# Expert weight loads: 28 converted blocks issued by SyncE on its own DMA queue

## The chip, the cores and the metric

The kernel runs as one program on the 8 cores of one Trainium2 chip. The time is device time in microseconds (us) of the slowest core. Cores 0 to 3 are one die, 4 to 7 the other. Each core has TensorE (PE), VectorE (DVE), ScalarE (ACT), GpSimd (POOL) and SyncE (SP), and 16 DMA engines. GpSimd's DMAs run on queue q0 ("software_dynamic"), SyncE's on queue q1 ("hardware_dynamic").

## What is computed

One layer of a diffusion backbone: a token mixer (retention heads and latent attention, one output projection), a residual and a norm, then a hierarchical mixture of gated MLP experts, a second residual and norm. The change is in the expert part:

```python
def hier_moe(x, w_group, b_group, w_route, b_route, w_gate, w_up, w_down):
    # 4 groups, top-1 group; 8 experts per group, top-2 of them; weight = p(group) * softmax
    ...
    for gi in range(N_GROUPS):
        hid = silu(einsum('td,edf->tef', t, w_gate[gi])) * einsum('td,edf->tef', t, w_up[gi])
        y = y + einsum('tef,efd->td', hid * gate[:, gi, :, None], w_down[gi])
```

There are 32 experts. Each has three float32 weights of 2048 x 512 (gate, up) or 512 x 2048 (down). The output is the latent stream, 4 x 2048 tokens of 2048. Each core has 1024 of these tokens.

## The kernel before

A core keeps its 1024 tokens and passes all 32 experts over them. Every token has two experts, so a core has 2048 (token, expert) pairs. They are sorted into tiles of 128 pairs: one tile for each expert, and 15 overflow tiles for experts with more than 128 pairs. `tile_order` (L35) interleaves them: experts 0, 1, overflow 0, experts 2, 3, overflow 1, and so on, 47 tiles; overflow 14 stands behind expert 29, and experts 30 and 31 come last. An overflow tile that no expert needs still runs on every engine; its weight loads are indirect DMAs whose indices are out of bounds, so that they move nothing.

A tile has three weight units, gate, up and down, so there are 141 units, numbered u = 3n + kind. A unit is 2 MB of bfloat16 in SBUF: 128 partitions with a row of 16 KB each. The five buffers `ring0` to `ring4` (L343) hold them, unit u in ring[u % 5]. The load of unit u waits until TensorE has finished with unit u - 5 (L477 to L479).

There are three sorts of load. `load_static` (L474) of most units reads 4 MB of float32 from the weights and converts on the way (L485). For the 28 units in `CAST` (L46) it reads `ewc` (L483), a copy in DRAM that is bfloat16 already and that the kernel makes earlier in the run (`cast`, L403); such a load reads 2 MB. They are the three units of experts 3, 7, 11, 13, 15, 19, 23, 27 and 31, and the gate unit of expert 21. `load_over` (L487) is the indirect load of an overflow tile (L492).

All of them are issued by GpSimd in `pool_program`, on one queue, in the order of the loop at L537: for tile n, load gate, load up, gather of the tokens of tile n + 1 (`xg`, L507), scatter of the results of tile n - 2 (`y2d`, L514), load down. So a row of GpSimd's queue stands in the order in which TensorE will need it. SyncE, in this stage, only waits at L604 for the last `up` unit, to load the second norm's weights after it (L606, L607) and then the results (L615).

TensorE, for tile n (L1095 to L1122): 16 matmuls for gate (L1100), 16 for up (L1106), the transposes of the next tile's tokens (L1091), the transposes of the hidden values (L1112), 16 matmuls for down (L1121). Ahead of gate, up and down it waits for the unit's semaphore (`unit`, L1076). ScalarE applies silu (L1432), VectorE multiplies (L2052) and scales the results (L2063). After the last scatter the results are read back and normed (L2066 on).

Of the kernel before, what the change touches and what calls it, by code (L numbers as in the profile page):

```python
# [31 lines left out]
NTILE = 32 + NOVER  # L32


def tile_order():  # L35


    order = []
    for x in range(32):
        order.append(("expert", x))  # L40
        if x % 2 == 1 and x < 2 * NOVER:
            order.append(("over", x // 2))
    return order


CAST = [(x, kind) for x in (3, 7, 11, 15, 19, 23, 27, 31, 13) for kind in range(3)] + [(21, 0)]  # L46
SEQ = tile_order()
SLOT = [x if what == "expert" else 32 + x for what, x in SEQ]

class Count:
# [8 lines left out]
    def up(self, sem, *event, by=1):  # L61
        self.value[sem] = self.value.get(sem, 0) + by
        self.at_event[(sem,) + event] = self.value[sem]
        return by

    def at(self, sem, *event):
        if self.known is None:
            return 1
        return self.known[(sem,) + event]
# [68 lines left out]
def program(known):  # L138
    nc = bass.Bass("TRN2", target_bir_lowering=False)
    C = Count(known)  # L140
# [36 lines left out]
    out = nc.dram_tensor("out", [NTOK, D], F32, kind="ExternalOutput")  # L177
    h2d = nc.dram_tensor("h2d", [NTOK, D], BF16, kind="Internal")
    ewc = nc.dram_tensor("ewc", [len(CAST) * 128, 8192], BF16, kind="Internal")
# [5 lines left out]
    def tile(name, kb, shape, dt=BF16, parts=128):  # L185
        t = nc.alloc_sbuf_tensor_at(name, [parts] + list(shape), dt, offset=base + int(kb * 1024))
        width[t.name] = int(np.prod(shape))
        return t

    def view(t, off, dims, parts=128):  # L190
        return bass.AP(t, off, [[width[t.name], parts]] + [list(d) for d in dims])
# [151 lines left out]
    ring = [tile("ring%d" % i, kb, [16, 512]) for i, kb in enumerate((73, 89, 155, 139, 41))]  # L343
# [11 lines left out]
    with st:  # L355
# [3 lines left out]
        def pview(b, off, dims, parts=128):  # L359
            return bass.AP(ps[b], off, [[512, parts]] + [list(d) for d in dims])  # L360

        names = ["pe", "act", "dve", "pool"]
        names += ["d_ident", "d_tb", "d_small", "d_cT", "d_LG", "d_rr", "d_rmw", "d_rmo", "d_gw", "d_wc", "d_kv", "d_qg", "d_wcq",
                  "d_wqr", "d_wqn", "d_wkv", "d_G1", "d_G2", "d_L1", "d_L2", "d_wr", "d_brt", "d_wk0", "d_wk1", "d_wv0", "d_wv1"]
        names += ["d_wada%d" % i for i in range(4)] + ["d_xt%d" % i for i in range(8)] + ["d_xo0", "d_xo1", "d_late0", "d_late1", "d_wo0", "d_wo1", "d_xr0", "d_xr1",
                  "d_out", "d_h2_0", "d_h2_1", "d_h2_2", "d_y0", "d_y1", "d_xg0", "d_xg1", "d_cast"]
        names += ["d_ring%d" % i for i in range(5)] + ["d_yy%d" % i for i in range(8)]
        S = {n: st.enter_context(nc.semaphore("s_" + n)) for n in names}
        at, up = C.at, C.up

        def laid_out(w, block, width):

            return bass.AP(w, block * 128 * width, [[width, 128], [1, width]])

        def row(t, width):
            return view(t, 0, [[1, width]])
# [9 lines left out]
        def pool_program(e):  # L386
# [80 lines left out]
            for cb in range(4):  # L467
                e.wait_ge(S["pe"], at("pe", "late", 14 + cb) if cb < 2 else at("pe", "F", cb - 2, 7))
                s = "d_wo%d" % (cb % 2)
# [4 lines left out]
            def load_static(n, kind, x):  # L474
                u = 3 * n + kind
                r, s = u % 5, "d_ring%d" % (u % 5)
                if u >= 5:  # L477
                    n2, k2 = divmod(u - 5, 3)
                    e.wait_ge(S["pe"], at("pe", ("gate", "up", "down")[k2], n2) if k2 < 2 else at("pe", "down", 4 * n2 + 3))  # L479
                if (x, kind) in CAST:  # L480
                    if (x, kind) == CAST[0]:
                        e.wait_ge(S["d_cast"], C.now("d_cast"))
                    e.dma_start(out=row(ring[r], 8192), in_=laid_out(ewc, CAST.index((x, kind)), 8192)).then_inc(S[s], up(s, "unit", u, by=16))  # L483
                    return
                e.dma_start(out=row(ring[r], 8192), in_=laid_out(ew[KINDS[kind]], x, 8192)).then_inc(S[s], up(s, "unit", u, by=16))  # L485

            def load_over(n, kind, j):  # L487
                u = 3 * n + kind
                r, s = u % 5, "d_ring%d" % (u % 5)
                n2, k2 = divmod(u - 5, 3)  # L490
                e.wait_ge(S["pe"], at("pe", ("gate", "up", "down")[k2], n2) if k2 < 2 else at("pe", "down", 4 * n2 + 3))
                e.indirect_dma_start(out=view(ring[r], 0, [[1, 8192]]), out_offset=None, in_=bass.AP(ew[KINDS[kind]], 0, [[8192, 4096], [1, 8192]]),  # L492
                                     in_offset=bass.IndirectOffsetOnAxis(ap=OIX[:, j:j + 1], axis=0), bounds_check=last_row, oob_is_err=False
                                     ).then_inc(S[s], up(s, "unit", u, by=16))

            def load(n, kind):
                what, x = SEQ[n]
                if what == "expert":
                    load_static(n, kind, x)
                else:  # L500
                    load_over(n, kind, x)
# [17 lines left out]
            for i in range(2):  # L519
                e.memset(xg[i][:, :], 0.0).then_inc(S["pool"], up("pool", "xg0", i))  # L520
            e.wait_ge(S["pe"], at("pe", "F", 3, 7))
            load(0, 0)
            load(0, 1)
            load(0, 2)
            e.wait_ge(S["dve"], at("dve", "h1b", 7))
            e.wait_ge(S["act"], at("act", "h2sq", 7))
# [29 lines left out]
        def sync_program(e):  # L556
# [8 lines left out]
            for i, (blk, src, t, j) in enumerate(A_TILES[:10]):  # L565
                if i >= 8:
                    e.wait_ge(S["act"], at("act", "xn", i - 8))
                s = "d_xt%d" % (i % 8)
# [4 lines left out]
            for t in range(8):  # L573
                if t >= 2:
                    e.wait_ge(S["act"], at("act", "xno", t - 2))
                s = "d_xo%d" % (t % 2)
# [13 lines left out]
            for n in range(32):  # L590
# [5 lines left out]
                s = "d_xr%d" % (n % 2)  # L596
# [4 lines left out]
            for t in range(8):  # L601
                e.wait_ge(S["act"], at("act", "h2n", t))
                e.dma_start(out=h2d.ap()[t * 128:(t + 1) * 128, :], in_=nb[t % 3][:, :]).then_inc(S["d_h2_%d" % (t % 3)], up("d_h2_%d" % (t % 3), "h2", t, by=16))
            e.wait_ge(S["pe"], at("pe", "up", NTILE - 1))  # L604
            e.wait_ge(S["pe"], at("pe", "down", 4 * NTILE - 1))
            e.dma_start(out=L2W[:, :], in_=bass.AP(ln2_w, 0, [[0, 128], [1, 2048]])).then_inc(S["d_L2"], 16)  # L606
# [3 lines left out]
            for t in range(8):  # L610
                for c in range(2):
                    s = "d_yy%d" % (4 * c + t % 4)
# [5 lines left out]
        def tensor_program(e):  # L618
# [83 lines left out]
            for what in "kv":  # L702
                s = "d_w%s1" % what
# [29 lines left out]
            for blk, (src, t0, nt) in enumerate(A_BLOCKS):  # L733
                for j in range(nt):
                    i = A_FIRST[blk] + j
# [287 lines left out]
            for cb in range(4):  # L1023
                e.wait_ge(S["d_wo%d" % (cb % 2)], at("d_wo%d" % (cb % 2), "wo", cb))
                for t in range(8):
                    n = cb * 8 + t
# [48 lines left out]

            def unit(n, kind):  # L1076
                u = 3 * n + kind
                s = "d_ring%d" % (u % 5)
                e.wait_ge(S[s], at(s, "unit", u))
                return u % 5  # L1080

# [13 lines left out]
            for n in range(NTILE):  # L1095
                e.wait_ge(S["act"], at("act", "xgT", n))
                e.wait_ge(S["dve"], at("dve", "xgT", n))
                r = unit(n, 0)
                for kc in range(16):
                    m = e.matmul(ps[2][:, :], lhsT=xgT[n % 2][:, kc, :], rhs=ring[r][:, kc, :], start=(kc == 0), stop=(kc == 15))  # L1100
                m.then_inc(S["pe"], up("pe", "gate", n))
                r = unit(n, 1)
                if n:
                    e.wait_ge(S["dve"], at("dve", "hid", n - 1))
                for kc in range(16):
                    m = e.matmul(ps[3][:, :], lhsT=xgT[n % 2][:, kc, :], rhs=ring[r][:, kc, :], start=(kc == 0), stop=(kc == 15))  # L1106
                m.then_inc(S["pe"], up("pe", "up", n))
                if n + 1 < NTILE:
                    token_transposes(n + 1)
                e.wait_ge(S["dve"], at("dve", "hid", n))  # L1110
                for fc in range(4):
                    m = e.transpose(psb[4][:, fc * 128:(fc + 1) * 128], hid[n % 2][:, fc * 128:(fc + 1) * 128], ident[:, :])  # L1112
                m.then_inc(S["pe"], up("pe", "hidT", n))
                r = unit(n, 2)
                e.wait_ge(S["dve"], at("dve", "hidT", n))
                for nb_ in range(4):
                    q = n * 4 + nb_
                    if q >= 3:
                        e.wait_ge(S["dve"], at("dve", "y", q - 3))
                    for fc in range(4):  # L1120
                        m = e.matmul(ps[5 + q % 3][:, :], lhsT=hidT[n % 2][:, fc, :], rhs=view(ring[r], fc * 2048 + nb_ * 512, [[1, 512]]), start=(fc == 0), stop=(fc == 3))  # L1121
                    m.then_inc(S["pe"], up("pe", "down", q))  # L1122
# [968 lines left out]
        with nc.Block() as block:  # L2091
            @block.gpsimd
            def _(e):
                pool_program(e)

            @block.sync
            def _(e):
                sync_program(e)

            @block.tensor  # L2100
            def _(e):
                tensor_program(e)

            @block.scalar
            def _(e):
                scalar_program(e)

            @block.vector
            def _(e):
                vector_program(e)  # L2110
# [3 lines left out]
def build():  # L2114
    table = program(None)[1]
    return program(table)[0]
# [145 lines left out]
```

## Time and profile before

| | us |
|---|---|
| median of 3 runs | 2670.93 |
| lowest and highest run | 2656.18, 2703.33 |
| the profiled execution | 2669.39 |
| its span on the slowest core, core 4 | 2667.8 |

The profile shows core 4. The experts' stage runs there from about 1410 us to 2558 us, and what follows up to 2668 us is the second norm. A "packet" of the DMA views is one row moved by one of the 16 DMA engines, for a weight unit one partition's row of 16 KB, so that each engine moves 8 of a unit's 128 rows. Sizes and GB/s are counted by what is written, so that a converting load reads twice of it. "To landing" is the time from a DMA's issue until its semaphore is complete.

### The profile page before, as it was taken

The page shows a single profiled execution, that of the slowest core. Times are in us where ns is not written, and L with a number is a line of the kernel's source. Part 1 is how long each engine was busy: PE and PEld are TensorE (multiplying, and loading weights), DVE is VectorE, ACT ScalarE, POOL GpSimd, SP SyncE. Part 2 cuts the span into 40 slices and gives each one's busy share as a digit, 9 for nine tenths or more (in the row PEclk, how much of TensorE's full clock was granted, in tenths as well). Part 3 has the DMA queues.
Part 4 walks back from the last instruction along what each step waited for, and adds up shares of the span by engine and source line. Part 5 has one row for each costly group of instructions (what it writes and reads, how often), then busy time and mean ns, then how long its engine had stood idle before and what let it go on. Part 6 is the DMA issues. An engine that isn't in the chain of part 4 may idle for free.

```text
span 2667.8 us, 30028 instructions; the slowest of 8 cores (2587.9 to 2667.8 us)
## 1 busy us (share of the span) xinstructions
PE 1681.2 (63%) x9424; PEld 819.2 (31%) x9564; DVE 1131.4 (42%) x2401; ACT 758.4 (28%) x1593; POOL 255.6 (10%) x332
## 2 busy tenths in 40 slices
PE   1259977787777888889526435646664746565620
PEld 1224453334433443334223212313331323222210
DVE  4343523455546777775853212312231323122248
ACT  3413524344444555530341101111111111111113
POOL 0000000000001000000002111212211212111100
PEclk9569988899999999999757777878887878788765
DMA  8999899998899999965657999999999999999974
GB/s 216 174 184 129 146 157 114 134 119 118 123 116 164 136 148 140 148 147 134 114 147 135 232 174 167 216 177 214 228 213 173 219 186 223 166 242 177 212 289 203
DMA packets 58552, 457.15 MB, mean 171 GB/s; under 512 B 20512, under 2 KB 20512, under 8 KB 28448
## 3 DMA queue, kind: packets, MB, share of 16 engines
q0 software_dynamic: 45008, 396.20, 83.8%
q1 hardware_dynamic: 13392, 59.02, 6.6%
q8 instruction: 83, 1.36, 0.2%
q14 instruction: 69, 0.57, 0.1%
HBM read 909.48 MB, written 120.59 MB: 386 GB/s over the span
## 4 chain that ended last, share of the span: by engine, by line
PE 35%; DMA 33%; DVE 14%; issue 7%; ACT 5%; another core or an unknown queue 4%; DVEq 1%; SPq 0%; POOL 0%; ACTq 0%; POOLq 0%
DMA ring<-ewc 11%; PE ps L652 8%; DMA ring<-ew_gate 7%; PE ps L1106 5%; PE ps L1121 4%; DMA ring<-ew_down,oix 4%; PE ps L1039 3%; PE ps L1100 3%; DMA wada<-w_ada 2%; DVE rec L1825 2%; PE ps L1003 2%; PE ps L987 2%; DMA ring<-ew_up 2%; DMA wkvD<-w_own 2%
## 5 line engine op out<-in xcount | busy, mean ns | idle before, releaser
L1106 PE MATMUL ps<-ring,xgT 128*128 128x512 bf16 x752 | 231.1, 476 | 178.6 <-DMA ring<-ew_up 140.6
L1121 PE MATMUL ps<-ring,hidT 128*128 128x512 bf16 x705 | 201.2, 449 | 214.2 <-DMA ring<-ew_down 168.8
L2052 DVE TENSOR_TENSOR hid<-ps,sgt 128x512 bf16<-128x512 f32 x47 | 32.5, 691 | 633.8 <-PE ps L1106 633.8
L1424 ACT ACTIVATE xgT<-ps,modsT 128x128 bf16<-128x128 bf16 x376 | 136.2, 467 | 418.6 <-PE ps L1091 418.6
L1100 PE MATMUL ps<-ring,xgT 128*128 128x512 bf16 x751 | 189.5, 411 | 74.2 <-DMA ring<-ew_gate 46.3
L2063 DVE SCALAR_TENSOR_TENSOR yt<-ps,gsl,G 128x512 f32<-128x512 f32 x188 | 136.5, 746 | 202.6 <-PE ps L1121 198.2
L1378 ACT ACTIVATE pt<-ps 128x512 bf16<-128x512 f32 x288 | 165.4, 599 | 147.6 <-PE ps L987 123.6
L1432 ACT ACTIVATE sgt<-ps 128x512 f32<-128x512 f32 x47 | 28.1, 597 | 575.8 <-PE ps L1100 575.7
L1106 PEld LDWEIGHTS ps<-ring,xgT 128*128 128x128 bf16 x752 | 85.9, 117 | 321.4 <-issue 275.3
L1121 PEld LDWEIGHTS ps<-ring,hidT 128*128 128x128 bf16 x752 | 79.9, 112 | 320.4 <-issue 273.3
L1100 PEld LDWEIGHTS ps<-ring,xgT 128*128 128x128 bf16 x752 | 77.0, 104 | 181.7 <-issue 108.8
L652 PE MATMUL ps<-wkvD,xm_own 128*128 128x512 bf16 x499 | 123.3, 405 | 11.7 <-DMA wkvD<-w_own 9.0
L1843 DVE TENSOR_TENSOR sumd<-sumd,pt 128x512 f32<-128x512 f32 x176 | 121.8, 692 | 19.6 <-DVE sumd L1843 0.9
L986 PE MATMUL ps<-qnh,knh 128*128 128x512 bf16 x266 | 103.3, 388 | 33.3 <-DVE qnh L1808 16.5
L652 PE MATMUL ps<-wqg,xm_own 128*128 128x512 bf16 x496 | 123.0, 400 | 1.0 <-issue 0.2
L1039 PE MATMUL ps<-wo,mixT 128*128 128x512 bf16 x502 | 112.1, 384 | 5.6 <-DVE mixT L1828 5.1
L987 PE MATMUL ps<-qrT,kpeT 128*128 128x512 bf16 x279 | 109.5, 393 | 6.1 <-ACT pt L1378 3.2
L1003 PE MATMUL ps<-pt,vh 128*128 128x512 bf16 x288 | 110.7, 393 | 1.1 <-ACT pt L1378 0.8
L2043 DVE TENSOR_SCALAR xgT<-ps,modsT 128x128 bf16<-128x128 bf16 x376 | 98.5, 333 | 0.2 <-DVE gsl L2037 0.2
L1488 DVE TENSOR_TENSOR t1D<-ps,rr 128x256 f32<-128x256 f32 x64 | 27.2, 424 | 158.0 <-ACT vt L1261 90.9
L626 PE MATMUL ps<-sTb,wada 128*128 128x2 bf16 x512 | 15.7, 165 | 105.7 <-DMA wada<-w_ada 105.7
L652 PEld LDWEIGHTS ps<-wkvD,xm_own 128*128 128x128 bf16 x512 | 51.7, 104 | 72.4 <-issue 25.7
(380 smaller groups left out, 2631.4 us busy)
## 6 DMA issues: line engine op xcount, KB each, us to landing
ring<-ewc POOLq DMA_DIRECT2D x28, 2048.0 KB, 37.1
ring<-ew_up POOLq DMA_DIRECT2D x23, 2048.0 KB, 23.8
ring<-ew_down POOLq DMA_DIRECT2D x23, 2048.0 KB, 36.3
ring<-ew_gate POOLq DMA_DIRECT2D x22, 2048.0 KB, 18.7
wlate<-w_late POOLq DMA_DIRECT2D x16, 2048.0 KB, 23.2
ewc<-ew_gate POOLq DMA_DIRECT2D x10, 2048.0 KB, 38.3
ewc<-ew_up POOLq DMA_DIRECT2D x9, 2048.0 KB, 53.7
ewc<-ew_down POOLq DMA_DIRECT2D x9, 2048.0 KB, 37.0
```

The lines of the kernel that those rows point to most:

```text
L652: m = e.matmul(ps[b][:, 0:n], lhsT=xm[src][:, kc, t * 128:(t + 1) * 128], rhs=w[:, kc, c0:c0 + n], start=(kc == 0), stop=(kc == 15))
L986: e.matmul(ps[b][:, :], lhsT=knh[h % 2][:, kt * 128:(kt + 1) * 128], rhs=qnh[h % 2][:, qb * 512:(qb + 1) * 512], start=True, stop=False)
L987: m = e.matmul(ps[b][:, :], lhsT=kpeT[:, kt * 128:(kt + 1) * 128], rhs=qrT[:, h, qb * 512:(qb + 1) * 512], start=False, stop=True)
L1003: m = e.matmul(ps[bO][:, :], lhsT=vh[h % 2][:, kt, :], rhs=p[:, :], start=(kt == 0), stop=(kt == 17))
L1039: m = e.matmul(ps[n % 8][:, :], lhsT=mixT[:, kc, t * 128:(t + 1) * 128], rhs=wo[cb % 2][:, kc, :], start=(kc == 0), stop=(kc == 15))
L1100: m = e.matmul(ps[2][:, :], lhsT=xgT[n % 2][:, kc, :], rhs=ring[r][:, kc, :], start=(kc == 0), stop=(kc == 15))
L1106: m = e.matmul(ps[3][:, :], lhsT=xgT[n % 2][:, kc, :], rhs=ring[r][:, kc, :], start=(kc == 0), stop=(kc == 15))
L1121: m = e.matmul(ps[5 + q % 3][:, :], lhsT=hidT[n % 2][:, fc, :], rhs=view(ring[r], fc * 2048 + nb_ * 512, [[1, 512]]), start=(fc == 0), sto ...
L1378: a(e.activation(out=PE_P[n % 8][:, :], in_=ps[E_BANK[("qk", u, kt)]][:, :], func=AF.Exp, scale=ATT_SCALE), "exp", u, kt)
L1424: a(e.activation(out=xgT[n % 2][:, kc, :], in_=psb[0][:, kc * 128:(kc + 1) * 128], func=AF.Identity, scale=modsT[:, 3, kc:kc + 1], bias=mo ...
L1843: v(e.tensor_tensor(out=s[:, :], in0=s[:, :], in1=p[:, :], op=ALU.add), "sum", u, kt)
L2063: v(e.scalar_tensor_tensor(out=yt[n % 2][:, c * 512:(c + 1) * 512], in0=ps[5 + q % 3][:, :], scalar=GSL[:, SLOT[n]:SLOT[n] + 1], in1=G2[:, ...
```

## The change

The 28 loads of `ewc` leave GpSimd's program: `load` returns at once for them. SyncE issues them in a loop of its own, in the order of the units, behind its stores of `h2d` and ahead of its wait for the last `up` unit. Each waits for the same event of TensorE as before, the end of unit u - 5. The wait for the end of all conversions moves with them. They have semaphores of their own (`d_cring0` to `d_cring4`), and TensorE's `unit` waits for the one that belongs to the unit.

```diff
+def converted(n, kind):
+    what, x = SEQ[n]
+    return what == "expert" and (x, kind) in CAST
+
+def ring_sem(u):
+    return ("d_cring%d" if converted(*divmod(u, 3)) else "d_ring%d") % (u % 5)
...
-                if (x, kind) in CAST:
-                    if (x, kind) == CAST[0]:
-                        e.wait_ge(S["d_cast"], C.now("d_cast"))
-                    e.dma_start(out=row(ring[r], 8192), in_=laid_out(ewc, CAST.index((x, kind)), 8192)).then_inc(S[s], up(s, "unit", u, by=16))
-                    return
...
             def load(n, kind):
                 what, x = SEQ[n]
+                if converted(n, kind):
+                    return
...
+            e.wait_ge(S["d_cast"], C.now("d_cast"))
+            for u in range(5, 3 * NTILE):
+                n, kind = divmod(u, 3)
+                if converted(n, kind):
+                    n2, k2 = divmod(u - 5, 3)
+                    e.wait_ge(S["pe"], at("pe", ("gate", "up", "down")[k2], n2) if k2 < 2 else at("pe", "down", 4 * n2 + 3))
+                    s = ring_sem(u)
+                    e.dma_start(out=row(ring[u % 5], 8192), in_=laid_out(ewc, CAST.index((SEQ[n][1], kind)), 8192)).then_inc(S[s], up(s, "unit", u, by=16))
             e.wait_ge(S["pe"], at("pe", "up", NTILE - 1))
...
             def unit(n, kind):
                 u = 3 * n + kind
-                s = "d_ring%d" % (u % 5)
+                s = ring_sem(u)
```

GpSimd's program before, from the gate load of expert 12 (ring4) to the up load of expert 14. The loads of `ewc` are expert 13's, those with `oix` overflow tile 6's:

```order
179 L485 DMA ring4_244<-ew_gate 128x8192
180 L485 DMA ring0_240<-ew_up 128x8192
...
183 L485 DMA ring1_241<-ew_down 128x8192
184 L483 DMA ring2_242<-ewc 128x8192
185 L483 DMA ring3_243<-ewc 128x8192
186 L507 DMA xg0_245<-h2d,tok_203 128x2048
187 L514 DMA y2d<-yt1_256,dest_202 2048x2048
188 L483 DMA ring4_244<-ewc 128x8192
189 L492 DMA ring0_240<-ew_gate,oix_205 128x8192
...
194 L485 DMA ring3_243<-ew_gate 128x8192
195 L485 DMA ring4_244<-ew_up 128x8192
```

The same place of GpSimd's program in the changed kernel (its lines lie 9 further down there, except for L492, which is the old L485):

```order
170 L492 DMA ring4_244<-ew_gate 128x8192
171 L492 DMA ring0_240<-ew_up 128x8192
...
174 L492 DMA ring1_241<-ew_down 128x8192
175 L516 DMA xg0_245<-h2d,tok_203 128x2048
176 L523 DMA y2d<-yt1_256,dest_202 2048x2048
177 L499 DMA ring0_240<-ew_gate,oix_205 128x8192
...
182 L492 DMA ring3_243<-ew_gate 128x8192
183 L492 DMA ring4_244<-ew_up 128x8192
```

The three loads of expert 13 are gone from it, and the gather and the scatter that stood between them stay. They are these of SyncE's program, where 85 to 87 are expert 11's, 88 to 90 expert 13's and 91 to 93 expert 15's:

```order
85 L620 DMA ring3_243<-ewc 128x8192
86 L620 DMA ring4_244<-ewc 128x8192
87 L620 DMA ring0_240<-ewc 128x8192
88 L620 DMA ring2_242<-ewc 128x8192
89 L620 DMA ring3_243<-ewc 128x8192
90 L620 DMA ring4_244<-ewc 128x8192
91 L620 DMA ring1_241<-ewc 128x8192
92 L620 DMA ring2_242<-ewc 128x8192
93 L620 DMA ring3_243<-ewc 128x8192
```

Nothing but other `ewc` loads stands between them there.

## Rows read from the trace of the kernel before

**Rows 1.** Waits by engine and line, whole span: SyncE's longest.

```profile
SPq L604 <- PE ps L1106: 1185.0, 1, 1185.0
```

**Rows 2.** Windows: us, busy by engine (instructions), clock, DMA share, GB/s written.

```profile
1410.00:2552.00 1142.00, 669.62 (x3113) 297.17 (x3160) 276.20 (x646) 162.67 (x416) 189.67 (x227) 0.80 0.97 200
...
1744.00:1784.00 40.00, 17.00 (x65) 6.64 (x63) 6.13 (x14) 3.50 (x9) 5.05 (x5) 0.71 1.01 164
...
1904.00:1914.00 10.00, 7.12 (x29) 2.73 (x27) 3.00 (x4) 0.60 (x1) 4.02 (x4) 0.93 1.01 349
...
2576.00:2604.00 28.00, 0.00 (x0) 0.00 (x0) 24.11 (x24) 13.93 (x14) 0.00 (x0) 0.50 1.00 413
```

**Rows 3.** Timeline of GpSimd, 1856 to 1925 us: start, us, instruction, idle before.

```profile
1868.37 0.59 POOL L485 DMA_DIRECT2D ring<-ew_down  x1
1871.50 0.56 POOL L483 DMA_DIRECT2D ring<-ewc  x1 [2.53 <-PE ps L1091]
1877.36 0.53 POOL L483 DMA_DIRECT2D ring<-ewc  x1 [5.30 <-PE ps L1121]
...
1880.81 0.57 POOL L483 DMA_DIRECT2D ring<-ewc  x1 [0.23 <-issue]
...
1912.83 1.01 POOL L492 DMA_INDIRECT ring<-ew_down,oix  x1 [0.93 <-PE ps L1100]
1920.51 0.58 POOL L485 DMA_DIRECT2D ring<-ew_gate  x1 [6.67 <-PE ps L1091]
```

**Rows 4.** These loads to landing, us, as in rows 3 (the first ewc left out).

```profile
ring<-ew_down POOLq DMA_DIRECT2D x1, 2048.0 KB, 33.8
...
ring<-ewc POOLq DMA_DIRECT2D x1, 2048.0 KB, 37.0
...
ring<-ewc POOLq DMA_DIRECT2D x1, 2048.0 KB, 39.5
...
ring<-ew_down,oix POOLq DMA_INDIRECT x1, 11.5
...
ring<-ew_gate POOLq DMA_DIRECT2D x1, 2048.0 KB, 14.1
```

**Rows 5.** Timeline of TensorE, 1885 to 1930 us.

```profile
1885.73 6.56 PE L1106 MATMUL ps<-ring,xgT 128*128 128x512 bf16 x16 [5.47 <-DMA ring<-ew_up]
...
1902.86 4.65 PE L1121 MATMUL ps<-ring,hidT 128*128 128x512 bf16 x15 [9.10 <-DMA ring<-ew_down]
1908.45 3.61 PE L1100 MATMUL ps<-ring,xgT 128*128 128x512 bf16 x16 [0.94 <-DMA ring<-ewc]
1914.65 5.30 PE L1106 MATMUL ps<-ring,xgT 128*128 128x512 bf16 x16 [2.59 <-DMA ring<-ewc]
...
1925.65 3.62 PE L1100 MATMUL ps<-ring,xgT 128*128 128x512 bf16 x16
```

**Rows 6.** DMA queues, 160 to 184 us: packets, MB, share of 16 engines.

```profile
q0 software_dynamic: 224, 3.15, 79.4%
q1 hardware_dynamic: 225, 1.71, 21.8%
```

**Rows 7.** DMA issues of the page: count, KB each, us to landing.

```profile
ring<-ewc POOLq DMA_DIRECT2D x28, 2048.0 KB, 37.1
...
GW<-ret_gn_w SPq DMA_DIRECT2D x1, 512.0 KB, 41.9
```

**Rows 8.** Overflow loads (L492): who waited for them.

```profile
  PE ps L1121: 18.7, 2
```

**Rows 9.** Timeline of TensorE, 2530 to 2560 us.

```profile
2534.55 4.54 PE L1121 MATMUL ps<-ring,hidT 128*128 128x512 bf16 x15 [8.86 <-DMA ring<-ew_down]
...
2546.96 5.30 PE L1106 MATMUL ps<-ring,xgT 128*128 128x512 bf16 x16 [2.75 <-DMA ring<-ewc]
...
2554.72 3.40 PE L1121 MATMUL ps<-ring,hidT 128*128 128x512 bf16 x15 [1.00 <-DVE hidT L2054]
```

**Rows 10.** The issue of converted loads (L483), ns min/median/max.

```profile
L483 POOL DMA_DIRECT2D ring<-ewc x28: 527/542/578, 1466.5 to 2514.6; - x28
```

More of the change, by code:

```diff
@@ L366, in program @@
                   "d_out", "d_h2_0", "d_h2_1", "d_h2_2", "d_y0", "d_y1", "d_xg0", "d_xg1", "d_cast"]
+        names += ["d_cring%d" % i for i in range(5)]
         names += ["d_ring%d" % i for i in range(5)] + ["d_yy%d" % i for i in range(8)]
```

## The prediction

> **What bounds the kernel now.** I read the waits first. SyncE stands 1185.0 us at L604 in one piece [rows 1], so it is free to issue loads at once in the whole experts' stage. Then the windows [rows 2]: from 1410 to 2552 us TensorE is busy 669.6 us of 1142, and the 16 DMA engines have a share of 0.97. So the DMA engines set the pace. A stretch of converting loads alone (1744 to 1784) writes 164 GB/s, so a unit of 2.097 MB takes 12.8 us of all 16 engines; a stretch of `ewc` loads (1904 to 1914) writes 349 GB/s, 6.0 us a unit.
>
> Next comes one place in detail, experts 12 and 13 and overflow 6. The down load of expert 12 is issued at 1868.37 [rows 3] and lands 33.8 us later [rows 4], at 1902.2; TensorE starts on it at 1902.86 after idling 9.10 us [rows 5]. The `ewc` loads of expert 13 are issued at 1871.50, 1877.36 and 1880.81 [rows 3], while expert 12's up load is still on its way (TensorE gets that at 1885.73 [rows 5]). They wait in the queue behind the down load: the second lands at 1877.36 + 37.0 = 1914.4, the third at 1880.81 + 39.5 = 1920.3 [rows 3, 4]. So the three together take 18.1 us behind the down load. Overflow 6's down load lands at 1912.83 + 11.5 = 1924.3 [rows 3, 4]: three weight loads, a gather and a scatter took 4.0 us, so these weight loads were empty. TensorE waited for the overflow weights of only 2 of 15 tiles [rows 8]; the others are empty on this core. Expert 14's gate load is issued at 1920.51, when TensorE has used expert 13's up unit (1914.65 + 5.30 = 1919.95), and lands 14.1 us later [rows 3 to 5]. A converting load alone needs 12.8, so there the DMA engines had just run out of weights: the ring of five holds three empty units, and the order in which units come decides when the next real load can start.
>
> **What the change removes.** 28 issues of 0.54 us leave GpSimd [rows 10], 15 us in all. It waits for TensorE in most places, and the queue behind it is full, so this is worth 0. The loads keep their slots and their wait on TensorE, and GpSimd asked for them in an order in which that wait was the only thing in the way (2.53 and 5.30 us of idle at the first two, on TensorE [rows 3]); the third came 0.23 us after a scatter. So no load starts notably earlier. The gather and the scatter that stood between them stay. I cost all this at 0; with the cover gone it would be at most the 15 us.
>
> **What it adds: overtaking.** In one queue the three `ewc` loads came after expert 12's down load. In two queues the engines serve both. Between 160 and 184 us GpSimd's queue had converting loads and SyncE's had loads of x: 224 packets of the one and 225 of the other went through, though those of GpSimd took 79.4% of the engines' time and SyncE's 21.8% [rows 6]. The engines take one row of each in turn, whatever a row costs, and serially (the shares add to 101%). Nothing is moved faster; the order changes.
>
> Now the place. When the first `ewc` load is issued, each engine has in GpSimd's queue, and ahead of the end of the down load, 8 rows of up, a gather, a scatter and 8 rows of down, over 30 rows of 8 a piece. SyncE's queue gets its 3 x 8 = 24 rows. One for one, all 24 pass before the last row of down. So the down load lands when all of it is through, at 1920.3 and not at 1902.2, and the `ewc` loads are all there by then. They are early for nothing: TensorE takes down first. From there it does down in 4.65 us, gate in 3.6 and up in 3.6 [rows 5] (the 5.30 us of up before follow an idle stretch), starting 0.7 us after the landing: 1920.3 + 0.7 + 11.9 = 1932.9. Add the 0.56 us between TensorE's end and the issue before (1919.95 to 1920.51). Expert 14's gate load is issued at 1933.4, 12.9 us later than before. In that time the DMA engines have nothing real to move, where before the 18.1 us of `ewc` rows covered TensorE's work. Of the 12.9, part comes back: the 4.0 us of gather, scatter and empty loads that stood ahead of the gate load now pass in the hole. I take half, so 10.9 us are lost per place (bounds 8.9 and 12.9).
>
> **How many places.** The pattern (expert of converting loads, expert of three `ewc` loads, empty overflow tile) stands at experts 7, 11, 13, 15, 19, 23 and 27: 7 x 10.9 = 76. Behind expert 3 comes overflow 1, one of the two real ones, whose loads wait in GpSimd's queue and keep the engines busy: 0 (at worst 12.9). Expert 21's one `ewc` load has real loads behind it too: 0. The last place is expert 31. The last `ewc` load is issued at 2514.6 and lands 37.1 us later [rows 7, 10], at 2551.7; expert 30's down unit was there at about 2534.2 [rows 9]. Now it lands at 2551.7, and TensorE has down, gate and up still to do: 0.6 + 4.65 + 3.6 + 3.6, then 2.5 us from the end of up to down (2552.26 to 2554.72) and 3.4 us of down [rows 9]: 2570.0 and not 2558.1, so 12. The sum is 76 + 12 = 88 us.
>
> **What comes back from outside.** At the end of the run SyncE's loads write 413 GB/s at a share of 1.00, while converting loads read 2 x 164 = 328 GB/s at the same share [rows 2]. So an engine is not at its limit in the experts' stage; something beyond the core holds it, most likely the other cores' traffic, which is gone or light at the end. If one core's holes let its neighbour run at 413, then 1 - 328/413 = 0.21 of each hole is given back: 0.21 x 76 = 16 us. No row shows that by itself; it is an estimate, with 0 as the other bound.
>
> The Trainium skill (HBM Reference, "Specifications (TRN2)") says that two cores share a stack and that a core alone gets about 425 GB/s where both streaming get about 358. By its figures the share given back would be 16%, 12 us, and the result 4 us above mine, an estimate from that page. The trace agrees that 413 is possible.
>
> So the sum is 88 - 16 = +72 us. Against the profiled execution's own 2669.39 us (span 2667.8) this gives 2741; the median of the runs is 1.5 us higher, so I forecast 2743, 2.7% slower. A measurement of this kernel can tell about 2%, 53 us.
>
> **The rivals.**
> *All of the loss, nothing given back.* If the neighbour's holes fall at the same moments (both cores run the same order), nobody profits: +88, up to 7 x 12.9 + 12 = 102, so 2760 to 2773. For it: the order is the same on all cores. Against it: the cores' spans differ, so they drift apart.
> *A smaller share for SyncE.* SyncE's rows of rows 6 are 8 KB; these have 16 KB. If such a row goes in two pieces, only 16 of 24 rows overtake, and down lands 12.1 us late, at 1914.3. TensorE then frees the slot at 1914.3 + 0.7 + 11.9, and the issue is at 1927.5, 7.0 late; less the 2.0 this is 5.0 x 7 = 35, plus 6 at the end, less 7 given back: +34, so 2705. In four pieces fewer than one load overtakes, and it is 0. For a small share speaks a 512 KB load on SyncE's queue that took 41.9 us [rows 7]; but it ran beside packets twice as long. Against it: rows 6.
> *No change, 2671.* The engines are the bound, and the same bytes go through. The Trainium skill says as much (DMA: Bandwidth & Descriptors, "Issuing engines are not separate DMA queues"): DMAs of all issuers run on the same engines and interleave, and a second issuer saves only its issue time. By that it would be the 15 us of issue, which lie off the path. I hold against it that the interleaving is the harm here, since a ring of five can't run ahead. In a stage with many free buffers I would believe it.
> *Faster.* The engines idle 3% of 1142 us, 34 us. If SyncE, which issues an `ewc` load the moment its slot is free, filled all of it without delaying a down load, the time would be 2637. It decides only if SyncE's rows go just where GpSimd's queue has none; rows 6 speak against it.
> That the change does not do what it says is excluded: the loads stand in SyncE's program in order, with nothing between.
>
> **How the numbers follow.** The forecast (+50 to +84) has 0.50, nothing given back 0.21, the smaller share 0.15, no change 0.10, faster 0.04. The first, less what lies under 53 us, and the second make 0.70 for slower; no change, the smaller share and most of faster make 0.27 for the same; 0.03 is left for faster by over 2%. The range runs from 2692, which takes in half of the smaller share, to 2775, the upper bound of the places, and leaves out the rest of that, no change and faster, some 2 in 10.
>
> **What would show it.** In the profile after: the DMA share from 1410 us to the stage's end falls to about 0.91, with a hole of some 11 us ahead of each gate load behind an empty overflow tile that follows an `ewc` expert; `ewc` loads land in about 20 us, not 37.1; the down load ahead of them takes some 50 us, not 33.8; TensorE's longest waits are for those down units, 25 us and more each, and it waits hardly for `ewc`. Windows with both queues show equal packets of both. If `ewc` still lands about 37 us after issue, the overtaking is wrong. If it overtakes and the stage is no longer, the ring's part is wrong. If converting loads come every 12.8 us still, nothing was given back.

## The result, and the profile after

The median went from 2670.93 us to 2782.97 us, a ratio of 1.043 (95% interval 1.040 to 1.047), so the kernel is slower by some 112 to 116 us. The forecast was 2743, with a range up to 2775.

Spans by core: core 4 went from 2667.8 us to 2770.4 us. The profile page is of core 0, since that was the slowest in this execution (2799.6 us), where cores 0 to 3 had a lower TensorE clock from the early stages on. So sizes are compared on core 4, and one place is shown on core 0, where the landing of every load is on record.

Windows over the experts' stage of core 4, from TensorE's first gate matmul to its last down matmul, in the kernel before and then in the changed kernel (columns as in [rows 2]):

```profile
1411.10:2558.10 1147.00, 673.63 (x3132) 298.76 (x3178) 279.09 (x649) 162.67 (x416) 189.67 (x227) 0.80 0.96 199
```

```profile
1398.50:2652.00 1253.50, 673.98 (x3180) 297.42 (x3180) 278.88 (x649) 162.68 (x416) 174.09 (x199) 0.77 0.88 182
```

The stage is 106.5 us longer. TensorE is busy for as long as before, 674 us. Share times length is what the DMA engines worked: 0.96 x 1147.0 = 1101 us before, 0.88 x 1253.5 = 1103 us after. The same work takes the same engine time; all of the loss is time in which the engines have nothing to move.

The DMA issues of core 4, changed kernel (they answer to the first of [rows 7]):

```profile
ring<-ewc SPq DMA_DIRECT2D x28, 2048.0 KB, 25.2
...
ring<-ew_down POOLq DMA_DIRECT2D x23, 2048.0 KB, 48.7
```

An `ewc` load lands after 25.2 us and not 37.1, while the down loads went from 36.3 us to 48.7. TensorE's longest waits for loads on core 4, changed kernel (us in total, times, longest):

```profile
PE ps L1123 <- DMA ring<-ew_up: 225.7, 21, 16.3
PE ps L1138 <- DMA ring<-ew_down: 222.7, 21, 16.5
```

Before, up had 140.6 us with 8.9 at the longest, and down 168.8 with 11.0. Waits for `ewc`, 29 us in 15 pieces before, are not in the list any more.

Now one place on core 0, the same that the prediction works through: expert 12 (converting), expert 13 (`ewc`) and overflow 6 (empty). GpSimd's timeline:

```profile
1927.60 0.55 POOL L492 DMA_DIRECT2D ring<-ew_up  x1 [5.45 <-PE ps L1138]
1928.45 1.05 POOL L516 DMA_INDIRECT xg<-h2d,tok  x1 [0.31 <-issue]
1929.81 1.04 POOL L523 DMA_INDIRECT y2d<-yt,dest  x1 [0.30 <-issue]
1930.89 0.57 POOL L492 DMA_DIRECT2D ring<-ew_down  x1
...
1996.53 0.58 POOL L492 DMA_DIRECT2D ring<-ew_gate  x1 [1.73 <-PE ps L1108]
```

Of these, in the same order, us to landing:

```profile
ring<-ew_up POOLq DMA_DIRECT2D x1, 2048.0 KB, 30.8
...
xg<-h2d,tok POOLq DMA_INDIRECT x1, 35.8
...
y2d<-yt,dest POOLq DMA_INDIRECT x1, 41.2
...
ring<-ew_down POOLq DMA_DIRECT2D x1, 2048.0 KB, 51.1
...
ring<-ew_gate POOLq DMA_DIRECT2D x1, 2048.0 KB, 18.1
```

and of SyncE's three loads, issued at 1933.86, 1939.72 and 1944.23:

```profile
ring<-ewc SPq DMA_DIRECT2D x1, 2048.0 KB, 24.1
...
ring<-ewc SPq DMA_DIRECT2D x1, 2048.0 KB, 23.9
...
ring<-ewc SPq DMA_DIRECT2D x1, 2048.0 KB, 26.5
```

Add issue and latency, and the landings come in pairs: up at 1958.4 with the first `ewc` at 1958.0, the gather at 1964.3 with the second at 1963.6, the scatter at 1971.0 with the third at 1970.7. Each of them moves its rows in 128 packets, 8 on every engine. Their sizes do not matter. A packet of the up load writes 16 KB and reads 32. Of the gather's 128 packets only 54 are rows of 4 KB, and the other 74 move 4 bytes each; of the scatter's, 106 are rows of 8 KB and 22 are of 4 bytes. (So a packet is not always a whole row: where an indirect DMA has no token to move, it seems to be 4 bytes.) Down has no partner left and comes last, at 1982.0. The queues say the same in packets (they answer to [rows 6]), first between 1941 and 1955 us, while up runs beside `ewc`, then between 1959 and 1963 us, while the gather does and the scatter begins:

```profile
q0 software_dynamic: 95, 1.56, 62.9%
q1 hardware_dynamic: 95, 1.56, 33.0%
```

```profile
q1 hardware_dynamic: 101, 1.43, 83.3%
q0 software_dynamic: 105, 0.23, 14.4%
```

The counts are equal or nearly so in both windows. The time that the two queues take is not, nor in the second window are the bytes.

TensorE there:

```profile
1982.94 6.13 PE L1138 MATMUL ps<-ring,hidT 128*128 128x512 bf16 x15 [16.30 <-DMA ring<-ew_down]
1988.91 3.62 PE L1117 MATMUL ps<-ring,xgT 128*128 128x512 bf16 x16
1992.36 3.62 PE L1123 MATMUL ps<-ring,xgT 128*128 128x512 bf16 x16
```

It idles 16.30 us for down, and then runs down, gate and up without a pause, since the `ewc` units have been there for over 10 us. Only then can the next gate load be issued, at 1996.53. What the DMA engines did meanwhile (windows, core 0; the next to last column is their share):

```profile
1982.00:1997.00 15.00, 13.93 (x63) 6.26 (x64) 3.69 (x5) 1.07 (x3) 4.50 (x5) 0.78 0.16 54
```

A share of 0.16 for 15 us. That is the hole. On core 4 the last 15 us ahead of the same gate load's issue have a share of 0.10; in the kernel before they had 0.89:

```profile
1905.50:1920.50 15.00, 11.47 (x55) 4.92 (x54) 2.56 (x4) 0.60 (x2) 4.02 (x4) 0.89 0.89 305
```

How far the end of each tile's down matmuls, counted from the first gate matmul, moved on core 4 against the kernel before (us, from TensorE's timelines):

| after the overflow tile behind | moved by | step |
|---|---|---|
| expert 5 (start) | -4.3 | |
| expert 7 | 12.9 | 17.2 |
| expert 9 | 14.5 | 1.6 |
| expert 11 | 24.1 | 9.6 |
| expert 13 | 38.3 | 14.2 |
| expert 15 | 51.0 | 12.7 |
| expert 17 | 51.0 | 0.0 |
| expert 19 | 68.2 | 17.2 |
| expert 21 | 68.1 | -0.1 |
| expert 23 | 81.3 | 13.2 |
| expert 25 | 81.8 | 0.5 |
| expert 27 | 91.2 | 9.4 |
| expert 29 | 94.0 | 2.8 |
| expert 31 (end) | 106.5 | 12.5 |

The seven places (experts 7, 11, 13, 15, 19, 23 and 27) step by 93.5 us in all, 13.4 each on average, with 9.4 at the least and 17.2 at the most. The end steps by 12.5. All the rest adds up to 0.5 us.

### The profile page after: what moved, and what is told of

It is laid out like the page before. It is cut to its first block, busy times and chain, and to the rows that moved or that the text cites. A ratio compares the mean times of both kernels' runs of the same rounds, so it can differ in the third digit from the quotient of the medians.

```text
span 2799.6 us, 30033 instructions; the slowest of 8 cores (2675.5 to 2799.6 us)
## 1 busy us (share of the span) xinstructions
PE 1788.9 (64%) x9424; PEld 856.4 (31%) x9564; DVE 1132.6 (40%) x2401; ACT 765.2 (27%) x1593; POOL 240.1 (9%) x304
## 4 chain that ended last, share of the span: by engine, by line
PE 42%; DMA 30%; DVE 9%; issue 6%; another core or an unknown queue 6%; ACT 4%; POOL 1%; SPq 0%; DVEq 0%; ACTq 0%; POOLq 0%
PE ps L669 14%; DMA ring<-ew_down 8%; DMA ring<-ew_gate 7%; DMA ring<-ew_up 5%; PE ps L1138 5%; PE ps L1123 4%; PE ps L1117 3%; PE ps L1020 2%; PE ps L1004 2%; PE ps L1056 2%; PE ps L1003 2%; DMA wada<-w_ada 2%; DMA xr<-x_own 2%; DMA ring<-ew_down,oix 2%
## 5 line engine op out<-in xcount | busy, mean ns | idle before, releaser
L1123 PE MATMUL ps<-ring,xgT 128*128 128x512 bf16 x752 | 212.2, 446 | 205.9 <-DMA ring<-ew_up 197.5
L1117 PE MATMUL ps<-ring,xgT 128*128 128x512 bf16 x751 | 188.8, 409 | 65.9 <-DMA ring<-ew_gate 56.7
L669 PE MATMUL ps<-wkvD,xm_own 128*128 128x512 bf16 x499 | 139.3, 443 | 2.7 <-ACT kpeT L1247 1.3
L669 PE MATMUL ps<-wqg,xm_own 128*128 128x512 bf16 x496 | 137.8, 436 | 1.4
L1056 PE MATMUL ps<-wo,mixT 128*128 128x512 bf16 x502 | 122.0, 407 | 5.8 <-DVE mixT L1845 5.1
L1004 PE MATMUL ps<-qrT,kpeT 128*128 128x512 bf16 x279 | 122.0, 437 | 4.6 <-issue 2.9
L1003 PE MATMUL ps<-qnh,knh 128*128 128x512 bf16 x266 | 115.8, 435 | 12.4 <-DVE qnh L1825 9.2
L1020 PE MATMUL ps<-pt,vh 128*128 128x512 bf16 x288 | 122.8, 437 | 1.0 <-ACT pt L1395 0.5
```

Of the source, the lines that this page charges most:

```text
L669: m = e.matmul(ps[b][:, 0:n], lhsT=xm[src][:, kc, t * 128:(t + 1) * 128], rhs=w[:, kc, c0:c0 + n], start=(kc == 0), stop=(kc == 15))
L1003: e.matmul(ps[b][:, :], lhsT=knh[h % 2][:, kt * 128:(kt + 1) * 128], rhs=qnh[h % 2][:, qb * 512:(qb + 1) * 512], start=True, stop=False)
L1004: m = e.matmul(ps[b][:, :], lhsT=kpeT[:, kt * 128:(kt + 1) * 128], rhs=qrT[:, h, qb * 512:(qb + 1) * 512], start=False, stop=True)
L1020: m = e.matmul(ps[bO][:, :], lhsT=vh[h % 2][:, kt, :], rhs=p[:, :], start=(kt == 0), stop=(kt == 17))
L1056: m = e.matmul(ps[n % 8][:, :], lhsT=mixT[:, kc, t * 128:(t + 1) * 128], rhs=wo[cb % 2][:, kc, :], start=(kc == 0), stop=(kc == 15))
```

## The experiments

Two theories stood against each other. *Overtaking*: the harm is in the order in which rows pass. *The queue itself*: loads on SyncE's queue, or two queues at work at once, cost time whatever their order. Ratios are against the kernel before on the same chip, with their 95% intervals.

### hold: SyncE waits for the down unit ahead

```diff
+                    if kind == 0:
+                        e.wait_ge(S[ring_sem(u - 1)], at(ring_sem(u - 1), "unit", u - 1))
                     e.wait_ge(S["pe"], ...)
```

> All 28 loads stay on SyncE's queue, but ahead of each converted expert SyncE also waits until the down unit of the tile before has landed, so that nothing overtakes it. Overtaking: the 110 us go, all but about 2 us per expert, since an ewc load is issued only when the engines have just run out of weights: before + 10 to 25 us. The queue itself (loads from two queues cost time whatever their order): still before + 80 to 110 us.

Measured: 1.012 (1.008 to 1.017), +33 us. The stage of core 4:

```profile
1382.60:2550.30 1167.70, 695.35 (x3180) 301.19 (x3180) 280.45 (x649) 162.68 (x416) 174.14 (x199) 0.79 0.94 195
```

It is 20.7 us longer than before, a bit over 2 us for each of the nine converted experts, which is what was expected of the stage. The whole kernel lost more than the 10 to 25 us that were expected, and why is open. With all 28 loads still on SyncE's queue, four fifths of the stage's loss are gone.

### one_queue_swapped: the order alone, on GpSimd's queue

```diff
-                    load(n, 0)
-                    load(n, 1)
+                    if not copied(n):
+                        load(n, 0)
+                        load(n, 1)
                     if n + 1 < NTILE:
                         gather(n + 1)
                     scatter(n - 2)
-                    load(n, 2)
+                    if copied(n + 1):
+                        for kind in range(3):
+                            load(n + 1, kind)
+                    if not copied(n):
+                        load(n, 2)
```

> All loads are on GpSimd's queue as before, but the three ewc loads of an expert are issued ahead of the down load of the tile before. SyncE issues none. Overtaking: the order alone does the harm, so the time is that of the changed kernel, before + 90 to 115 us. The queue itself: before, within 10 us.

Measured: 1.042 (1.037 to 1.047), 111 us. On core 4:

```profile
1396.10:2633.00 1236.90, 673.27 (x3180) 297.13 (x3180) 278.83 (x649) 162.68 (x416) 189.68 (x227) 0.77 0.89 185
```

One queue, GpSimd issues everything, and the loss is back: 89.9 us of stage on core 4 and 96.3 on average over the eight cores, where the changed kernel lost 94.8 on average. The second queue is not needed for it. The down load is also issued some 13 us later here than before, since GpSimd first waits for the slots of the `ewc` loads; but at expert 13's place, where it is issued at 1882.00, the DMA engines have a share of 0.98 from 1880 to 1920 us, so they lacked nothing to move. TensorE's wait for down there:

```profile
1922.61 6.38 PE L1129 MATMUL ps<-ring,hidT 128*128 128x512 bf16 x16 [28.77 <-DMA ring<-ew_down]
```

### gate_sp and down_sp: which of the three loads overtakes

`gate_sp` leaves the ten gate loads on SyncE's queue, `down_sp` the nine down loads; the rest of `ewc` is read by GpSimd as before.

```diff
-    return what == "expert" and (x, kind) in CAST
+    return what == "expert" and (x, kind) in CAST and (kind == 0)
```

> Only the ten gate loads of ewc are on SyncE's queue; the up and down loads of ewc stay on GpSimd's. Overtaking: the gate load takes 6 us out of the way of the down load ahead, and the up load lands when it did before, so that the slot for the next converting load comes free about 1 us later: before + 0 to 15 us. The queue itself: 10 of 28 loads, before + 30 to 40 us.

> Only the nine down loads of ewc are on SyncE's queue; gate and up of ewc stay on GpSimd's. Overtaking: each takes 6 us out of the cover that stood behind the up load, so gate, up and the slot that up frees come about 5 us later at 8 places: before + 30 to 50 us, though it is one load fewer than in gate_sp. The queue itself: as gate_sp measured, 0.1%.

Measured: `gate_sp` 1.001 (0.999 to 1.004), as overtaking has it; the queue itself would have been 30 to 40 us. `down_sp` 1.005 (1.003 to 1.007), 14 us, and 26.6 us on the stage of core 4: the sign and the order of the two are right, the size is not, it was to be 30 to 50. At expert 11's place the gate load of `ewc` landed 4.9 us after the down load ahead of it, and the up load 4.9 us after that, where I had taken 6.0. This explains a part of the difference; for the rest no run was made.

### even_sp and even_pool: other experts are converted

```diff
-CAST = [(x, kind) for x in (3, 7, 11, 15, 19, 23, 27, 31, 13) for kind in range(3)] + [(21, 0)]
+CAST = [(x, kind) for x in (2, 6, 10, 14, 18, 22, 26, 30, 12) for kind in range(3)] + [(21, 0)]
```

> The nine experts that are read from ewc are 2, 6, 10, 12, 14, 18, 22, 26, 30 in place of 3, 7, 11, 13, 15, 19, 23, 27, 31, so that each stands behind an overflow tile and ahead of a converting expert; all 28 loads are SyncE's. Overtaking: an ewc load's slot comes free only when the converting loads ahead have been used, so at most the one down load is met halfway, and the next converting loads are in flight in any case: before, within 15 us. The queue itself: before + 80 to 110 us, since as many loads are on the second queue.

> The kernel before with the ewc experts of even_sp (2, 6, 10, 12, 14, 18, 22, 26, 30), all loads on GpSimd's queue. With even_sp it tells what the queue costs where nothing can overtake to harm. Overtaking: equal to even_sp within 10 us. A version faster than before is possible, since a converting down load of 12.8 us is in flight where the next real gate load waits for its slot: before - 10 to + 5 us.

Measured: `even_sp` 1.003 (1.000 to 1.006), `even_pool` 1.001 (0.998 to 1.004). On core 4, `even_sp` and then `even_pool`:

```profile
1397.30:2538.20 1140.90, 678.16 (x3180) 297.95 (x3180) 280.79 (x649) 162.67 (x416) 173.85 (x199) 0.81 0.96 200
```

```profile
1415.50:2559.70 1144.20, 676.42 (x3132) 300.10 (x3178) 279.08 (x649) 162.88 (x416) 190.26 (x227) 0.80 0.96 199
```

With the same 28 loads on the second queue, but each converted expert standing ahead of a converting one, the change costs nothing that matters: over the eight cores the stage is 3.8 us shorter than before in `even_sp` and 3.7 in `even_pool`. Neither is faster than the kernel before as a whole.

### sp_half and sp_quarter: smaller rows on SyncE's queue

```diff
-                    e.dma_start(out=row(ring[u % 5], 8192), in_=laid_out(ewc, CAST.index((SEQ[n][1], kind)), 8192)).then_inc(S[s], up(s, "unit", u, by=16))
+                    up(s, "unit", u, by=32)
+                    for part in range(2):
+                        e.dma_start(out=view(ring[u % 5], part * 4096, [[1, 4096]]),
+                                    in_=bass.AP(ewc, CAST.index((SEQ[n][1], kind)) * 128 * 8192 + part * 4096, [[8192, 128], [1, 4096]])).then_inc(S[s], 16)
```

`sp_quarter` has four parts of 2048 and by=64.

> The changed kernel, but each ewc load is two DMAs on SyncE's queue, of the left and the right half of every partition's row: 16 rows of 8 KB per engine in place of 8 of 16 KB. Overtaking row by row: of the 48 rows of an expert about 32 pass before the down load ahead has landed, so the third load no longer overtakes and covers TensorE's work: half of the loss, before + 40 to 60 us. If the engines shared by time or by bytes between queues, or if the queue itself cost, it would stay at before + 100 to 120 us.

> As sp_half, with four DMAs of a quarter row each, 4 KB: 32 rows per engine and load. Overtaking row by row: about one load of the three passes ahead of the down load: before + 0 to 15 us, though 112 DMAs are now on the second queue. Sharing by time or bytes, or a cost of the queue itself: before + 100 us or more.

Measured: `sp_half` 1.022 (1.015 to 1.029), 59 us; `sp_quarter` 1.008 (1.005 to 1.010), 21 us, 6 more than expected at most. The stage of core 4 in the two:

```profile
1407.70:2610.10 1202.40, 660.35 (x3132) 297.57 (x3178) 278.92 (x649) 162.68 (x416) 174.17 (x199) 0.78 0.91 190
```

```profile
1401.00:2569.00 1168.00, 656.45 (x3132) 296.53 (x3178) 278.92 (x649) 162.67 (x416) 174.15 (x199) 0.78 0.95 195
```

The bytes, the slots and the queue are those of the changed kernel. What differs is the number of rows, 8, 16 and 32 per engine and load (and with it the number of DMAs, 28, 56 and 112), and the stage's loss falls from 106.5 to 55.4 and 21.0 us. An engine that shared by bytes or by time would have made no difference between them. The Trainium skill says that each engine goes round robin between its queues and drains a whole packet, typically some 9 to 17 descriptors, before it switches (DMA: Bandwidth & Descriptors, "Queues, rings and completion order"). The round robin agrees with this trace, the length of a turn does not: an engine has only 8 rows of a load, so with turns of 9 descriptors and more, one for each row, a whole load would have passed in one, and the loads would not have landed in pairs 0.3 to 0.7 us apart. A turn here is one row, whatever its size.

### late_scatter_sp and late_scatter_pool: why a place costs more than 10.9 us

```diff
                     load(n, 0)
+                    if SEQ[n - 1][0] == "over" and n >= 3:
+                        scatter(n - 3)
                     load(n, 1)
                     ...
-                    scatter(n - 2)
+                    if SEQ[n][0] != "over":
+                        scatter(n - 2)
                     load(n, 2)
```

> The changed kernel, but the scatter that GpSimd issues in an overflow tile comes after the gate load of the next tile in place of ahead of it. In the changed kernel that scatter is issued only when the delayed down unit has been used, so its rows stand ahead of the gate load that ends the hole (16.7 us to landing in place of 14.1). If that is why a place costs 13.6 us and not 10.9: 2 to 2.5 us less at 8 places, before + 90 to 100 us. If the scatter passes in the hole for nothing: before + 112 us, as the changed kernel.

> The same move of the scatter in the kernel before, all loads on GpSimd's queue: the control. The engines are hardly idle at these places, so before - 10 to + 5 us under either reading.

Measured: `late_scatter_sp` 1.044 (1.035 to 1.054), no better than the changed kernel, and the control 1.005 (1.003 to 1.008), 14 us slower where -10 to +5 was expected. On core 4 the stage of `late_scatter_sp` lost 94 us and not 106.5, but on core 0 it lost 114, and over the eight cores 108 on average, where the changed kernel lost 95. So the move gains nothing, and the theory that the scatter's place makes a place dearer falls. The 14 us of the control are not in its stage, whose length over the eight cores is that of the kernel before to 0.3 us on average; where they are is open.

### one_in_flight: how fast rows go when every core loads less

```diff
-                    n2, k2 = divmod(u - 5, 3)
+                    n2, k2 = divmod(u - 1, 3)
```

(in `load_static` and in `load_over`)

> The kernel before, but each weight load from unit 5 on waits until TensorE has used the unit just before it, so that one load is in flight and the DMA engines of all cores idle a third or more of the stage. One look, to read how fast rows go when the other cores load less. If the pace of a converting load (12.8 us for 2.097 MB, 164 GB/s at a share of 1.01) is set by traffic shared with other cores, it quickens towards the 206 GB/s written that 413 GB/s of reading would give, 10 us. If it is set inside the core, it stays at 164 GB/s per full share. Time about 1.5 times the stage: 3200 to 3400 us.

Measured: 3650.2 us, well over the 3200 to 3400 expected: I had left out how long a load takes to start and to be complete when none is queued behind another. This is one run. A window of core 4, and one of its loads to landing:

```profile
1500.00:3500.00 2000.00, 726.31 (x2896) 297.51 (x2940) 266.49 (x606) 150.31 (x387) 179.93 (x216) 0.69 0.47 107
```

```profile
ring<-ew_down POOLq DMA_DIRECT2D x23, 2048.0 KB, 13.2
```

107 GB/s at a share of 0.47 is 228 GB/s for a full share, converting and `ewc` loads taken together; before it was 199/0.96 = 207. A converting load takes 13.2 us from issue to landing, all included, where in the full stage its rows alone took 12.8. So rows do go faster when all cores load less. The pace in the stage is set in part outside the core. That this is the neighbour on the same memory, as the Trainium skill has it (HBM Reference, "Specifications (TRN2)"), no run here shows.

## Why the prediction was right or wrong

*In short.* The mechanism was right and its size too small. Two terms of the sum failed: what one place costs (10.9 us forecast, 13.4 measured), and the 16 us that the other cores' holes were to give back to the slowest core (nothing came back on core 4).

*Right: what bounds the kernel, and where the harm is.* The DMA engines set the pace, the engines take one row of each queue in turn, the three `ewc` loads pass ahead of the down unit that TensorE needs first, and the engines then stand idle while TensorE works through three units. Each part shows in the trace after, and the order was shown to be enough by `one_queue_swapped`, the rows by `sp_half` and `sp_quarter`. The rivals "no change", "a smaller share" and "faster" fell. The Trainium skill's remark that DMAs of all issuers run on the same engines and interleave (DMA: Bandwidth & Descriptors, "Issuing engines are not separate DMA queues") holds; that the time then stays the same did not follow.

*Right: which places count.* Experts 7, 11, 13, 15, 19, 23 and 27 and the end, and not expert 3 nor 21. The end was to cost 12 and cost 12.5. `ewc` loads were to land in about 20 us and took 25.2 on core 4; the down load ahead of them was to take some 50 us and took 51.1 at core 0's place.

*Missed: one sign.* TensorE's longest waits were to be for the down units, 25 us and more each. They were 16.5 us at the most on core 4, and its waits for up units were as long, 16.3. I had let all three `ewc` loads hold up only down. But the first of them runs beside the up load (it landed within 0.4 us of it), so up is late as well, and TensorE's idle time falls into two waits. The sum is not touched by this, as it goes by the landing of down. In `one_queue_swapped`, where the `ewc` loads stand behind up, the wait for down is 28.77 us, and the one for up ahead of it 5.94.

*Wrong: the size of one place.* I had 10.9 us (8.9 to 12.9), and it is 13.4. The delay of the next gate load's issue was 12.9 in the sum, and that is nearly all of it. The term that fails is the half of 4.0 us that I gave back for the gather, the scatter and the empty loads. Some of that work did move in the hole (0.16 of 15.0 us on core 0), but nothing came sooner by it: the gate load that ends the hole landed 18.1 us after its issue there, and 14.1 before. Without this term the seven places make 90 us and not 76, against 93.5 measured. The last 0.5 us of a place fit the down matmuls, for which I took 4.65 us from a single row. At the seven places of core 0 they took 4.7 to 6.1 us, and from the landing of down to the issue of the gate load passed 13.7 us on average, against the 13.2 of the sum. With steps from 9.4 to 17.2 us, so small a rest can't be told for certain. I looked for the reason in the scatter's place and did not find it there.

*Wrong: what comes back from outside.* I took 16 us off the slowest core. On core 4 the engines worked 1101 us before and 1103 after, so nothing came back. Core 6 shows that it can. Its stage before and after:

```profile
1411.90:2490.00 1078.10, 672.53 (x3180) 295.68 (x3180) 278.60 (x649) 162.68 (x416) 189.69 (x227) 0.81 0.96 200
```

```profile
1409.90:2563.10 1153.20, 649.75 (x3132) 296.32 (x3178) 278.60 (x649) 162.90 (x416) 174.61 (x199) 0.78 0.87 187
```

0.96 x 1078.1 = 1035 us of work became 0.87 x 1153.2 = 1003, and its stage lost 75.1 us in place of 106.5. Over the eight cores the stages lost between 75 and 115 us, 95 on average. So some cores do get something back, core 6 twice what I had reckoned, and others nothing, and the kernel's time is that of the slowest core. That maximum was missing from the sum. (Core 0, the slowest of the profiled execution, lost 76.6 us in its stage, but entered it at 1458.9 us, some 50 us later than before.) The runs' spans say a little more of cores 0 and 1. Of the changed kernel's runs one has 2773.3 and 2745.4 us for them, another 2748.3 and 2772.4: where one ends later, the other ends earlier by about as much. Whether a core gets anything back depends perhaps on when its neighbour has its holes; the cores' traces have no common clock, so this was not shown.

*The two together.* 14 us of cover and 16 us of return, and 3.5 us that the seven places cost beyond it, bring the forecast's 72 to 106, which is core 4's 106.5. The remaining 6 to 10 us up to the measured 112 to 116 are not accounted for. The DMA share was to fall to about 0.91 and fell to 0.88, which is the same miss: the same work in a stage that is longer still. The rival "nothing given back" had 2760 to 2773 and stood closest, with 0.21; my range ended on its upper bound, 2775, and the result lies 8 us above it.

## What to carry to other kernels

A single in-order queue is also a schedule: when the DMA engines are the bound and the buffers are few, moving loads to a second queue moves nothing faster, but lets loads that are needed later pass those needed first. Before splitting a queue, take the load that lands last after the split and ask what can be issued until it has been used; if the answer is nothing, the engines' idle time is the price, once per place. Where loads must overtake, smaller rows on the second queue or converted blocks placed ahead of long loads gave most of it back here, and when a shared resource returns time to some cores, the slowest may be the one that gets none.

## What the runs showed of the hardware

Between GpSimd's queue and SyncE's, a DMA engine alternates packet by packet, whatever the packet's size: 95 and 95 packets while rows of 16 KB met rows of 16 KB that cost twice the time, 105 and 101 while rows of 16 KB met a gather's rows of 4 KB and its packets of 4 bytes. Loads of 128 packets that ran side by side landed within 0.7 us of each other. With rows of 16, 8 and 4 KB on SyncE's side the stage lost 106.5, 55.4 and 21.0 us. And the engines wrote 228 GB/s at a full share when all cores left them idle half the time, 207 when they did not.
